# Router logits from the unnormed residual rows, as rows of tokens, in a two-block transformer kernel

## The chip, the cores and the metric

One Trainium2 chip, one NeuronCore of it, one launch. The metric is the device time of the launch in microseconds (us), lower is better. The engines are TensorE (PE in the profile, its weight loads PEld), VectorE (DVE), ScalarE (ACT), GpSimd (POOL) and SyncE (SP), which issues most of the transfers.

## The reference, cut to what matters

Two transformer blocks on 1,024 tokens of width 1,024, all in float32. The change lies in the second block, between the attention's output projection and the experts:

```
def rmsnorm_2(x, g):
    r = xf * lax.rsqrt(jnp.mean(xf * xf, axis=-1, keepdims=True) + EPS)
    return (r * g.astype(jnp.float32)).astype(x.dtype)
def modulate(h, shift, scale):
    return h * (1 + scale) + shift

x = x + gt1 * (jnp.concatenate([att, conv], axis=-1) @ w_out[l])
h2 = modulate(rmsnorm_2(x, g_ffn[l]), sh2, sc2)
x = x + gt2 * expert_choice_ffn(h2, w_router[l], w_gate[l], w_up[l], w_down[l])

def expert_choice_ffn(h, w_router, w_gate, w_up, w_down):
    aff = jax.nn.softmax((h @ w_router).astype(jnp.float32), axis=-1)
    g, idx = lax.top_k(jnp.swapaxes(aff, 1, 2), cap)
    xs = jax.vmap(lambda hb, ib: hb[ib])(h, idx)
    a = jnp.einsum('becd,edf->becf', xs, w_gate)
    u = jnp.einsum('becd,edf->becf', xs, w_up)
    y = jnp.einsum('becf,efd->becd', jax.nn.silu(a) * u, w_down) * g[..., None]
```

There are 16 experts; each takes its 128 best tokens. The router product may be taken either on h2, or on x with the norm's gain folded into the router's weights, multiplied by the row's inverse root afterwards, with the shift's own product added.

## The kernel before, in words

Every engine has a program of its own, written out by hand; semaphores hold them together, and an engine works strictly down its program. Activations lie transposed: 128 partitions are features, 8 slices (k) make the width, tokens run along the row. `xT` is the residual x, `hT` is h2. Tokens are worked in two halves of 512.

The output projection (`output_part2`, PE) has 16 parts, called part 0 to 15 here: parts 0 to 7 give the eight feature slices of the first half, 8 to 15 those of the second. A part is 24 matmuls of 512 columns (three products for each of eight k), and its weights come over ACT (`weight_high`, L1537) and POOL (`weight_low`, L2656), two parts ahead at most. DVE adds each part into xT (`gated`, L2426). ACT squares the slices and DVE adds the squares (`squares`, `sums`, L1939). Then PE sums over partitions (`mean`, L682), ACT takes the root, DVE inverts it (L1951) and lays it on a diagonal (L1952), PE spreads it over all partitions (`spread`, L689) and ACT copies it out (L1375). Norm 12 is that of the first half, norm 13 that of the second.

With the spread inverse root, DVE makes hT (`scaled`, L2433) and ACT adds the shift (`shift`, L1683). Only then do the logits follow: `logits` (L1203) with experts as rows, a copy out by ACT, `logit_rows` (L1211) to turn them into rows of tokens, softmax on DVE and ACT (`affinity`). For the first half this stands between the parts of the second half of the projection, for the second half behind them.

In the same stretch 16 row tiles (xT and hT of 128 tokens each, turned by PE into rows, `row_turn`, L1194) go over PSUM and ACT (`row_out`, L1824) into two buffers `tok` and from there by SP to DRAM (`store_row`), where the experts' rows are gathered later. Row tiles 0 to 3 are xT and 4 to 7 hT of the first half, 8 to 11 xT and 12 to 15 hT of the second.

Behind the second half's affinities DVE picks the 128 best tokens of every expert (L2473 to L2501: 16 rounds of MAX8 and MATCH_REPLACE8, merges, counting; its end is called "positions done"). PE meanwhile multiplies the second gate (L1253, weights `in_w_ada` in slots 8 to 11), then broadcasts positions (L1260) with matmuls whose result nobody reads between them (`fill`, L1271); DVE and ACT count indices; GpSimd gathers rows; and with x_lo (L2527) ready, PE begins the experts (L1292 to L1294), three products each for 24 slices of weights for every expert. SP streams 12 MB of weights for each expert through 12 slots.

SP too works in order: behind the last part it loads the first expert's gate weights (4 MB), stores rows 8 and 9, then waits for hT of the second half, loads the second gate's weights and stores rows 10 to 15.

Of the kernel before, what the change touches and what calls it, by code (L numbers as in the profile page):

```python
# [56 lines left out]
def bass_two_blocks(nc, T):  # L57
# [3 lines left out]
    with ExitStack() as ctx:  # L61
# [120 lines left out]
        tok = [view(34, ROW), view(38.5, ROW)]  # L182
# [4 lines left out]
        lgT = view(43, S)[0:NE]  # L187
        hT = view3(144, KT, S)
        posbf = view(140, 512)[0:NE].bitcast(BF16)
        wr = view(32, KT * NE).rearrange("p (k e) -> p k e", k=KT)  # L190
        cntj = view(192, S)
# [6 lines left out]
        silu_b = view3(48, KT, P)  # L198
# [28 lines left out]
        sden = tiny[:, 456:460]  # L227

# [65 lines left out]
        s_rope = sem("rope1_loaded")  # L294
# [43 lines left out]
        s_rp = sem("rope2_loaded")  # L338
# [4 lines left out]
        s_lgc = sem("logits_copied")  # L343
        s_lg = sem("logits_computed_or_in_rows")
# [3 lines left out]
        s_tkst = [sem("rows_stored0"), sem("rows_stored1")]  # L348
# [6 lines left out]
        s_sb = sem("silu_columns_ready")  # L355
# [121 lines left out]
        def row_bank(j):  # L477

            return (4 if j < 8 else 0) + 2 * (j % 2)
# [14 lines left out]
        def _(sp):  # L494
# [100 lines left out]
            for g, src in enumerate(IN2):  # L595
# [4 lines left out]
                if g == 0:  # L600
                    sp.wait_ge(s_alo, 2 * FT)
                    sp.dma_start(rope2, T["rope2"]).then_inc(s_rp, 16)
            out2 = T["w_out2"].rearrange("p (g n) -> p g n", n=ITEM)
            def store_row(j):

                h, t = row_tile(j)
                sp.wait_ge(s_rte, j + 1)
                dst, n = (h_d, ROW) if h else (acc_d, D)
                sp.dma_start(dst[t * P:(t + 1) * P, :], tok[j % 2][:, 0:n]).then_inc(s_tkst[j % 2], 16)
# [22 lines left out]
            expert_weights(0, 0)  # L632
            for j in range(8, 10):
                store_row(j)
# [3 lines left out]
            for j in range(10, 2 * NT):  # L638
                store_row(j)
            sp.dma_start(gt2B, T["b_ada_2"][:, 5 * D:6 * D].to_broadcast([P, D])).then_inc(s_late, 16)  # L640
            sp.dma_start(g_fin, T["g_final_2"].rearrange("(a d) -> a d", a=1).to_broadcast([P, D])).then_inc(s_late, 16)
            for b in range(2):
                sp.wait_ge(s_tkst[b], 16 * NT)
            expert_weights(1, 0, None, range(2))
            sp.wait_ge(s_g2, 1)
            expert_weights(1, 0, None, range(2, 4))
            sp.wait_ge(s_gat[0], 16)
# [23 lines left out]
        def _(pe):  # L671
# [511 lines left out]
            def row_turn(j):  # L1183
# [3 lines left out]
                if 2 <= j < 8 or j >= 10:  # L1187
                    pe.wait_ge(s_rte, j - 1)
                if j == 1:
                    pe.wait_ge(s_rs, 13)  # L1190
                if j == 5:
                    pe.wait_ge(s_aff, 1)
# [4 lines left out]
            def logits(half):  # L1197

                pe.wait_ge(s_rte, 4 + 4 * half)
                pe.wait_ge(s_late, 16)  # L1200
                for k in range(KT):
                    pe.wait_ge(s_hb, (3 + half) * KT + k + 1)
                    m = pe.matmul(ps[0:NE, 7, :], wr[:, k, :], hT[:, k, half * HALF:(half + 1) * HALF], start=(k == 0), stop=(k == KT - 1))  # L1203
                m.then_inc(s_lg, 1)

            def logit_rows(half):

                pe.wait_ge(s_lgc, half + 1)
                for i in range(4):
                    t = 4 * half + i  # L1210
                    m = pe.transpose(ps[:, 6, i * NE:(i + 1) * NE], lgT[:, t * P:(t + 1) * P], ident[0:NE, 0:NE])  # L1211
                m.then_inc(s_lg, 1)
# [4 lines left out]
            output_part2(KT + 1, {2: lambda: spread(12)})  # L1217
            for i in range(2):
                output_part2(KT + 2 + i, {1: lambda: row_turn(2 * i), 5: lambda: row_turn(2 * i + 1)})
            output_part2(KT + 4, {0: lambda: logits(0), 6: lambda: logit_rows(0)})  # L1220
            output_part2(KT + 5, {5: lambda: row_turn(4)})
            output_part2(KT + 6, {1: lambda: row_turn(5), 5: lambda: row_turn(6)})
            output_part2(KT + 7, {1: lambda: row_turn(7)})
# [20 lines left out]
            for j in range(12, 2 * NT):  # L1244
                row_turn(j)

            pe.wait_ge(s_sb, 1)
# [1617 lines left out]
```

## Time and profile before

| | |
|---|---|
| time, median of 3 runs | 2595.23 us (2590.98 to 2603.85) |
| span of the profiled execution | 2589.8 us |
| its own time | not shown apart from the span; the lowest of the three runs is 1.2 us longer than the span |
| PE busy | 2447.2 us, 94% of the span |
| DVE, ACT, POOL busy | 1600.7, 1254.2 and 685.6 us |
| mean granted TensorE clock | 0.980 |
| moved from and to HBM | 361.6 and 21.05 MB |

A row of the timeline begins with the start in us from the span's start and the time taken in us; then the engine, the line of the code, the operation and its operands. What stands in square brackets is idle time of the engine ahead of it, and what ended that. A float32 matmul leaves two records, a transpose one. A row of the chain of waits has a start, a length and what the chain ran over.

### The profile page before, as it was taken

How to read it: one execution, taken by the hardware profiler on the slowest of the kernel's cores; microseconds unless marked ns; L12 is line 12 of the kernel's file. 1: busy time of each engine (PE TensorE's matmuls, PEld its weight loads, DVE VectorE, ACT ScalarE, POOL GpSimd, SP SyncE). 2: the span in 40 equal slices, each digit the busy share in tenths (PEclk: the TensorE clock that was granted, in tenths of full speed). 3: DMA queues.
4: the chain of work that ended last, by engine and by line, in shares of the span. 5: the costliest groups of instructions: out<-in, count | busy, mean ns of one | idle time of the engine just before them, and what ended most of it. 6: DMA issues, size and time to landing. Idle time of an engine off the chain costs nothing.

```text
span 2589.8 us, 32555 instructions
## 1 busy us (share of the span) xinstructions
PE 2447.2 (94%) x11378; PEld 1909.0 (74%) x11378; DVE 1600.7 (62%) x2439; ACT 1254.2 (48%) x1852; POOL 685.6 (26%) x396
## 2 busy tenths in 40 slices
PE   8999899999999999989999899989997999999996
PEld 5787567777778877877778777766763888888884
DVE  5032887756643347664533634588346999999997
ACT  4122554434443322443333421277344888888886
POOL 1222100113434467334456322121220110111100
PEclk9999999999999999999999999999998999999998
DMA  7100000022222263212222211000138999999995
GB/s 278 49 33 17 34 1 1 1 114 82 81 82 97 97 227 146 79 68 97 97 98 97 82 65 49 33 1 1 66 104 314 402 387 393 391 386 390 395 376 219
DMA packets 86599, 384.03 MB, mean 148 GB/s; under 512 B 7980, under 2 KB 9180, under 8 KB 71520
## 3 DMA queue, kind: packets, MB, share of 16 engines
q1 hardware_dynamic: 81744, 365.25, 37.0%
q0 software_dynamic: 4752, 17.43, 2.5%
q8 instruction: 61, 1.00, 0.2%
q14 instruction: 42, 0.34, 0.0%
HBM read 361.60 MB, written 21.05 MB: 148 GB/s over the span
## 4 chain that ended last, share of the span: by engine, by line
PE 65%; issue 16%; DVE 7%; POOL 7%; ACT 3%; DMA 1%; POOLq 0%; SPq 0%; DVEq 0%; ACTq 0%
PE ps L947 7%; PE ps L949 7%; PE ps L948 7%; PE ps L1292 7%; PE ps L1294 7%; PE ps L1293 7%; POOL w_lo L2656 5%; PE ps L756 3%; POOL a_lo L2660 2%; PE ps L902 2%; PE ps L826 2%; PE ps L828 2%; PE ps L827 2%; PE ps L748 2%; PE ps L1142 2%
## 5 line engine op out<-in xcount | busy, mean ns | idle before, releaser
L2656 POOL TENSOR_TENSOR w_lo<-arena,w_hi 128x1024 fp32r<-128x1024 f32 x188 | 459.4, 2444 | 757.4 <-ACT w_hi L1537 753.2
L2532 DVE TENSOR_TENSOR e_lo<-arena,e_hi 128x1024 fp32r<-128x1024 f32 x384 | 454.0, 1219 | 44.1 <-ACT e_hi L1864 32.3
L1864 ACT ACTIVATE e_hi<-arena 128x1024 fp32r<-128x1024 f32 x384 | 404.0, 1061 | 101.7 <-PE ps L1294 101.7
L1537 ACT ACTIVATE w_hi<-arena 128x1024 fp32r<-128x1024 f32 x188 | 198.4, 1055 | 367.8 <-PE ps L949 367.8
L947 PE MATMUL ps<-h_hi,w_hi 128*128 128x512 f32 x848 | 341.5, 403 | 20.2 <-POOL w_lo L2656 6.7
L948 PE MATMUL ps<-h_lo,w_hi 128*128 128x512 f32 x848 | 335.3, 395 | 0.0
L949 PE MATMUL ps<-h_hi,w_lo 128*128 128x512 f32 x848 | 335.3, 395 | 0.0
L947 PEld LDWEIGHTS ps<-h_hi,w_hi 128*128 128x128 f32 x848 | 162.4, 192 | 65.1 <-issue 27.1
L1292 PE MATMUL ps<-e_hi,x_hi 128*128 128x512 f32 x512 | 202.2, 395 | 3.1 <-DVE x_lo L2527 2.8
L1294 PE MATMUL ps<-e_lo,x_hi 128*128 128x512 f32 x512 | 199.4, 390 | 0.0
L1293 PE MATMUL ps<-e_hi,x_lo 128*128 128x512 f32 x512 | 199.3, 389 | 0.0
L949 PEld LDWEIGHTS ps<-h_hi,w_lo 128*128 128x128 f32 x848 | 162.2, 191 | 35.2
L948 PEld LDWEIGHTS ps<-h_lo,w_hi 128*128 128x128 f32 x848 | 162.6, 192 | 33.5 <-issue 1.2
L2223 DVE SCALAR_TENSOR_TENSOR arena<-ps,cols,arena 128x511 f32<-128x511 f32 x88 | 63.8, 746 | 194.2 <-ACT arena L1623 194.2
L947 PE MATMUL ps<-a_hi,w_hi 128*128 128x512 f32 x352 | 140.5, 399 | 8.5 <-POOL a_lo L2660 4.8
L948 PE MATMUL ps<-a_lo,w_hi 128*128 128x512 f32 x352 | 137.9, 392 | 0.0
L949 PE MATMUL ps<-a_hi,w_lo 128*128 128x512 f32 x352 | 137.8, 391 | 0.0
L1623 ACT ACTIVATE arena<-ps,cols 128x512 f32<-128x512 f32 x88 | 63.7, 774 | 137.2 <-PE ps L949 136.3
L1939 DVE TENSOR_TENSOR arena<-arena 128x512 f32<-128x512 f32 (+2 forms) x85 | 84.8, 998 | 71.0 <-ACT arena L1364 66.9
L2761 POOL DMA_INDIRECT residual_rows<-arena,tiny x15 | 27.3, 1822 | 358.7 <-DVE arena L2539 358.7
L1292 PEld LDWEIGHTS ps<-e_hi,x_hi 128*128 128x128 f32 x512 | 96.2, 188 | 22.5 <-DVE x_lo L2527 3.0
L1294 PEld LDWEIGHTS ps<-e_lo,x_hi 128*128 128x128 f32 x512 | 96.1, 188 | 20.2
(372 smaller groups left out, 5068.8 us busy)
## 6 DMA issues: line engine op xcount, KB each, us to landing
arena<-in_w_up SPq DMA_DIRECT2D x108, 1024.0 KB, 5.8
arena<-in_w_down SPq DMA_DIRECT2D x86, 1024.0 KB, 7.1
arena<-in_w_gate SPq DMA_DIRECT2D x64, 1024.0 KB, 9.2
arena<-in_w_in SPq DMA_DIRECT2D x18, 1024.0 KB, 4.7
arena<-in_w_out SPq DMA_DIRECT2D x16, 1024.0 KB, 4.8
arena<-in_w_ada SPq DMA_DIRECT2D x12, 1024.0 KB, 12.7
arena<-in_w_ada SPq DMA_DIRECT2D x24, 512.0 KB, 6.6
routed_rows<-arena SPq DMA_DIRECT2D x8, 520.0 KB, 2.6
```

The costliest lines, as they stand in the source:

```text
L756: i = pe.matmul(ps[:, value_bank(w, isdense(w)), 0:HD], probsT[w % 2][:, j * P:(j + 1) * P], group(w)[2](w % 8, j), start=(j == 0), stop=( ...
L947: pe.matmul(out, w_hi[:, q, w], hi, start=start, stop=False)
L948: pe.matmul(out, w_hi[:, q, w], lo, start=False, stop=False)
L949: return pe.matmul(out, w_lo[:, q, w], hi, start=False, stop=stop)
L1292: pe.matmul(out, hi[:, k, :], e_hi[:, r, w], start=(k == 0), stop=False)
L1293: pe.matmul(out, lo[:, k, :], e_hi[:, r, w], start=False, stop=False)
L1294: m = pe.matmul(out, hi[:, k, :], e_lo[:, r, w], start=False, stop=(k == KT - 1))
L1537: act_e.activation(w_hi[:, q, :], slot[c][:, q * D:(q + 1) * D], ACT.Copy).then_inc(s_whi, 1)
L1864: act_e.activation(e_hi[:, (2 * sl + a) % RING, :], slot[sl][:, a * D:(a + 1) * D], ACT.Copy).then_inc(s_ehi, 1)
L1939: v.tensor_tensor(sm[:, 0:n], sm[:, 0:n], sqs[k % 2][:, 0:n], ALU.add).then_inc(s_add, 1)
L2532: v.tensor_tensor(e_lo[:, r, :], slot[sl][:, a * D:(a + 1) * D], e_hi[:, r, :].bitcast(F32), ALU.subtract).then_inc(s_elo, 1)
L2656: gp.tensor_tensor(w_lo[:, q, :], slot[c][:, q * D:(q + 1) * D], w_hi[:, q, :].bitcast(F32), ALU.subtract).then_inc(s_wlo, 1)
```

## The change

The logits no longer wait for h2. The router's weights are multiplied by the norm's gain once (`wr_scaled`). For the first half, `first_logits` stands inside part 9: eight matmuls give the shift's own product (one row, spread over all partitions), and 32 give logits as rows of tokens (xT as the stationary side, 16 columns of weights). For the second half `second_logits(k)` multiplies slice k of four token tiles as soon as `gated` has made it, into a place of its own for every k; DVE adds the eight places, multiplies by the inverse root (one number for each row), adds the shift (`affinity_shifted`). DVE then builds the diagonal of norm 13. The second half's hT is made by GpSimd (times the inverse root) and ACT (gain and shift). Rows use three `tok` buffers; row tiles 0 to 7 share one PSUM place. `second_gate` reads a broadcast of the gate's input instead of `silu_b`, and half of it stands in the place of the `fill` matmuls. SP's order of loads and stores behind the last part is new.

On PE, from the start of part 10 to the first half's logits, the parts' other matmuls left out. Before:

```order
L947 MATMUL ps<-o_hi,w_hi 128x512 [waits tile_evacuated_dve,weight_low_ready]
...
L1194 MATMUL ps<-const,arena 128x128 x8
...
L1194 MATMUL ps<-const,arena 128x128 [waits inverse_root_ready]
L1194 MATMUL ps<-const,arena 128x128 x7
...
L1203 MATMUL ps<-arena 16x512 [waits late_params_loaded,row_tile_evacuated,shifted,tile_evacuated_dve,weight_low_ready]
```

The same engine from part 9 to part 10 afterwards (the parts' own matmuls left out):

```order
L1207 MATMUL ps<-arena,tiny 128x16 [waits router_weights_scaled]
L1207 MATMUL ps<-arena,tiny 128x16 x7
L1216 MATMUL ps<-arena 128x16 [waits tile_evacuated_act,tile_evacuated_dve]
L1216 MATMUL ps<-arena 128x16 x31
...
L1200 MATMUL ps<-const,arena 128x128 x8
...
L1226 MATMUL ps<-arena 128x16 [waits logits_shifted,tile_evacuated_dve]
L1226 MATMUL ps<-arena 128x16 x3
...
L1200 MATMUL ps<-const,arena 128x128 [waits row_tile_evacuated]
```

The logits of the first half have moved from the head of part 12 into part 9, a piece of the second half's stands in part 10, and row tile 1 now waits until ACT has taken row tile 0 out.

On PE behind the last part, up to the transposes that DVE's choice of tokens waits for (L682 mean, L689 spread, L1238 the transposes). Before:

```order
L682 MATMUL ps<-const,arena 128x1 [waits squares_summed,row_tile_evacuated]
...
L689 MATMUL ps<-arena,const 128x128 [waits inverse_root_on_diagonal]
...
L1203 MATMUL ps<-arena 16x512 [waits shifted,late_params_loaded,row_tile_evacuated]
L1203 MATMUL ps<-arena 16x512 [waits shifted] x7
...
L1211 MATMUL ps<-const,arena 128x16 [waits logits_copied]
...
L1238 MATMUL ps<-const,arena 128x128 [waits affinity_done]
```

Afterwards (L688 is the mean, L695 the spread, L1200 a row tile, L1251 the transposes):

```order
L1226 MATMUL ps<-arena 128x16 [waits tile_evacuated_act]
...
L688 MATMUL ps<-const,arena 128x1 [waits squares_summed]
...
L695 MATMUL ps<-arena,const 128x128 [waits inverse_root_on_diagonal]
...
L1200 MATMUL ps<-const,arena 128x128 x8
L1251 MATMUL ps<-const,arena 128x128 [waits affinity_done]
```

The logits and their turning have left the stretch between the spread and the transposes; a row tile still stands there.

On SP, behind the last part. Before (L609 stores a row tile):

```order
L629 DMA arena<-in_w_gate 128x2x1024 x3
L609 DMA residual_rows<-arena 128x1024 [waits row_tile_evacuated] x2
L637 DMA arena<-in_w_ada 128x2x1024 [waits shifted]
L637 DMA arena<-in_w_ada 128x2x1024 x3
L609 DMA routed_rows<-arena 128x1040 [waits row_tile_evacuated] x4
```

Afterwards (L612 stores a row tile):

```order
L612 DMA residual_rows<-arena 128x1024 [waits row_tile_evacuated]
L632 DMA arena<-in_w_gate 128x2x1024
...
L632 DMA arena<-in_w_up 128x2x1024
L646 DMA arena<-in_w_ada 128x2x1024 [waits shifted]
L612 DMA routed_rows<-arena 128x1040 [waits row_tile_evacuated]
L646 DMA arena<-in_w_ada 128x2x1024
```

Every store now stands between two loads, and half of the gate weights stand behind the store of row tile 8.

The diff, cut to its core:

```diff
-        tok = [view(34, ROW), view(38.5, ROW)]
+        tok = [view(34, ROW), view(38.5, ROW), view(43, ROW)]
@@ PE
-                if 2 <= j < 8 or j >= 10:
+                if 1 <= j < 8:
+                    pe.wait_ge(s_rte, j)
+                if j >= 10:
                     pe.wait_ge(s_rte, j - 1)
+            def first_logits():
+                logits_shift()
+                pe.wait_ge(evv, T_OUT2 + 4)
+                pe.wait_ge(eva, T_OUT2 + 4)
+                for i in range(4):
+                    for k in range(KT):
+                        m = pe.matmul(ps[:, 7, i * NE:(i + 1) * NE], xT[:, k, i * P:(i + 1) * P], wr_scaled[:, k, :], start=(k == 0), stop=(k == KT - 1))
                 m.then_inc(s_lg, 1)
+            def second_logits(k):
+                pe.wait_ge(eva if k % 2 else evv, T_OUT2 + 4 + k // 2 + 1)
+                if k == 0:
+                    pe.wait_ge(s_rm, 1)
...
-            output_part2(KT + 1, {2: lambda: spread(12)})
+            output_part2(KT + 1, {2: lambda: spread(12), 5: first_logits})
-            output_part2(KT + 4, {0: lambda: logits(0), 6: lambda: logit_rows(0)})
+            output_part2(KT + 4, {3: lambda: second_logits(2)})
...
+            for k in range(6, KT):
+                second_logits(k)
+            mean(13)
...
             row_turn(8)
-            pe.wait_ge(s_rte, 8)
-            mean(13)
             spread(13)
             row_turn(9)
-            logits(1)
-            row_turn(10)
-            logit_rows(1)
-            row_turn(11)
...
+            second_gate(range(4))
...
-            fill(1)
+            second_gate(range(4, 5))
             pe.wait_ge(s_cna, 1)
             positions(3, 6)
-            fill(1)
+            second_gate(range(5, 6))
...
@@ ACT
             root(13)
+            act_e.activation(apad[:, 0:1], epst, ACT.Exp)
+            router_exp(1)
+            spread(13)
             row_out(8)
             row_out(9)
-            spread(13)
-            shift_half(1, range(KT))
+            for k in range(KT):
+                act_e.wait_ge(s_hp, k + 1)
+                act_e.activation(hT[:, k, hi], hT[:, k, hi], ACT.Identity, bias=mod[:, 24 + k, 0:1], scale=gsc[:, 2, k:k + 1]).then_inc(s_hb, 1)
+                if k in (2, 5):
+                    row_out(10 + k // 3)
@@ DVE
             scaled(0, rs, range(4))
+            affinity_shifted(0)
             gated(KT + 1)
             scaled(0, rs, range(4, KT))
...
-            scaled(1, inverse(13), range(KT))
...
+            inverse_root(13)
+            affinity_shifted(1)
+            on_diagonal(13)
             affinity(1)
...
@@ GpSimd
+            gp.wait_ge(s_rs, 14)
+            for k in range(KT):
+                gp.tensor_tensor(hT[:, k, HALF:S], xT[:, k, HALF:S], NORM_AT[13][2], ALU.mult).then_inc(s_hp, 1)
```

## Rows read from the trace of the kernel before

**Rows 1.** Experts' stretch: us; busy PE, PEld, DVE, ACT, POOL; clock; DMA share; GB/s

```profile
2145.00:2320.00 175.00, 175.00 (x807) 142.68 (x806) 162.40 (x150) 144.22 (x145) 21.71 (x25) 1.00 1.02 388
```

**Rows 2.** Waits, 2005 to 2560 us: who, for whom, us in all, times, longest

```profile
ACT e_hi L1864 <- PE ps L1294: 100.8, 318, 4.3
```

**Rows 3.** The chain of waits, 1870 to 2012 us

```profile
1887.71 0.87 PE ps L1194 x8
...
1901.64 3.11 issue
1904.76 8.57 PE ps L1203 x16
...
1950.52 9.58 PE ps L1203 x16
...
1964.14 7.25 DMA residual_rows<-arena
...
1976.64 15.43 PE ps L1253 x32
```

**Rows 4.** Timeline of PE: first records of parts 9, 10, 11, of positions, of experts

```profile
1880.51 0.39 PE L947 MATMUL ps<-o_hi,w_hi 128*128 128x512 f32 x1
...
1886.86 0.39 PE L947 MATMUL ps<-o_hi,w_hi 128*128 128x512 f32 x1
...
1894.10 0.39 PE L947 MATMUL ps<-o_hi,w_hi 128*128 128x512 f32 x1
...
1992.00 1.46 PE L1260 MATMUL ps<-arena,maskbf 16*128 16x512 bf16 x6
...
2004.93 0.50 PE L1292 MATMUL ps<-e_hi,x_hi 128*128 128x512 f32 x1 [2.79 <-DVE x_lo L2527]
```

**Rows 5.** Timeline of ACT: row tiles 0 and 1 taken out

```profile
1893.79 1.92 ACT L1824 ACTIVATE arena<-ps 128x1024 f32<-128x1024 f32 x2
```

**Rows 6.** Timeline of DVE from the last part to positions done

```profile
1939.56 0.75 DVE L2426 SCALAR_TENSOR_TENSOR arena<-ps,tiny,arena 128x512 f32<-128x512 f32 x1 [2.41 <-PE ps L949]
...
1943.46 0.18 DVE L1951 RECIPROCAL tiny<-tiny 128x4 f32<-128x4 f32 x1 [1.50 <-ACT tiny L1371]
1943.67 0.69 DVE L1952 SCALAR_TENSOR_TENSOR arena<-tiny,const 128x512 f32<-128x512 f32 x1
...
1961.51 0.23 DVE L2440 TENSOR_REDUCE tiny<-ps 128x4 f32<-128x64 f32 x1 [4.61 <-PE ps L1211]
1961.77 0.22 DVE L2441 TENSOR_TENSOR tiny<-ps,tiny 128x64 f32<-128x64 f32 x1
...
1963.77 0.42 DVE L2473 COPY arena<-ps 128x256 f32<-128x256 f32 x1 [0.53 <-PE ps L1238]
1964.23 0.43 DVE L2476 MAX8 arena<-arena 128x8 f32<-128x256 f32 x1
...
1989.44 1.27 DVE L2501 SCALAR_TENSOR_TENSOR arena<-arena,tiny 16x1024 bf16<-16x1024 f32 x1
```

**Rows 7.** Busy time in stretches of 2 us, columns as in the first group

```profile
1946.00:1948.00 2.00, 1.29 (x7) 0.88 (x5) 0.00 (x0) 0.68 (x1) 0.00 (x0) 0.50 1.03 420
...
1976.00:1978.00 2.00, 1.36 (x2) 0.84 (x3) 1.83 (x7) 0.54 (x1) 0.00 (x0) 0.50 0.98 393
```

**Rows 8.** GpSimd on 128x512: count, ns min/median/max, first and last start

```profile
L2660 POOL TENSOR_TENSOR a_lo<-arena,a_hi x44: 1263/1356/2267, 891.3 to 1428.4; 128x512 fp32r<-128x512 f32 x44
```

**Rows 9.** Stores of xT's row tiles, issue to landing

```profile
DMA to landing us min/median/max: 2.6/7.1/10.5
```

**Rows 10.** Timeline: a GpSimd product, DVE's sum of squares beside it, and alone

```profile
1905.57 2.35 POOL L2656 TENSOR_TENSOR w_lo<-arena,w_hi 128x1024 fp32r<-128x1024 f32 x1 [6.45 <-ACT w_hi L1537]
...
1906.04 2.42 DVE L1939 TENSOR_TENSOR arena<-arena 128x512 f32<-128x512 f32 x1 [5.71 <-ACT arena L1364]
...
1932.83 0.69 DVE L1939 TENSOR_TENSOR arena<-arena 128x512 f32<-128x512 f32 x1 [2.05 <-ACT arena L1364]
```

**Rows 11.** The page's costliest groups: busy us, mean ns of one, idle before

```profile
L947 PEld LDWEIGHTS ps<-h_hi,w_hi 128*128 128x128 f32 x848 | 162.4, 192 | 65.1 <-issue 27.1
```

More of the change, by code:

```diff
@@ L347, in bass_two_blocks @@
         s_aff = sem("affinity_done")
-        s_tkst = [sem("rows_stored0"), sem("rows_stored1")]
+        s_tkst = [sem(f"rows_stored{b}") for b in range(3)]
         s_at = sem("affinity_transposed")
@@ L477, in row_bank, with rows_kept @@
         def row_bank(j):
-            return (4 if j < 8 else 0) + 2 * (j % 2)
+            return 4 if j < 8 else 2 * (j % 2)
+        def rows_kept(b):
+            return 16 * len(range(b, 2 * NT, 3))
         def row_tile(j):
@@ L631, in _ @@
             sp.wait_ge(tps, 2 * (T_OUT2 + 8))
-            expert_weights(0, 0)
-            for j in range(8, 10):
-                store_row(j)
+            expert_weights(0, 0, None, range(2))
+            store_row(8)
+            expert_weights(0, 0, None, range(2, 3))
+            store_row(9)
+            expert_weights(0, 0, None, range(3, 4))
+            store_row(10)
+            expert_weights(1, 0, None, range(2, 3))
+            store_row(11)
+            expert_weights(1, 0, None, range(3, 4))
             sp.wait_ge(s_hb, 5 * KT)
@@ L1243, in _, with second_gate @@
             m.then_inc(s_at, 1)
[L1244 removed]
+            for j in range(10, 2 * NT):
                 row_turn(j)
[L1247 to L1255 removed]
+            def second_gate(ks):
+                for k in ks:
+                    if k % 2 == 0:
+                        loaded("gate2", 8 + k // 2, 0)
+                    for c in range(2):
+                        m = pe.matmul(ps[:, 2 + c, :], scT[:, k, 0:1].to_broadcast([P, P]), slot[8 + k // 2][:, (k % 2) * D + c * 512:(k % 2) * D + (c + 1) * 512],
+                                      start=(k == 0), stop=(k == KT - 1))
+                    if k == KT - 1:
+                        m.then_inc(s_g2, 1)
+            pe.wait_ge(s_rte, 2 * NT)
+            second_gate(range(4))
             def positions(e, bank):
@@ L1266, in _ @@
             pe.wait_ge(s_cnt, 1)
-            def fill(n):
-                for _ in range(n):
-                    pe.matmul(ps[:, 4, :], con("mean"), const[:, 0:512], start=True, stop=True)
-            fill(1)
+            second_gate(range(4, 5))
             pe.wait_ge(s_cna, 1)
             positions(3, 6)
-            fill(1)
+            second_gate(range(5, 6))
             pe.wait_ge(s_cnt, 2)
             positions(4, 0)
-            fill(2)
+            second_gate(range(6, 7))
             pe.wait_ge(s_cna, 2)
@@ L1283, in _ @@
             positions(6, 0)
-            fill(1)
+            second_gate(range(7, 8))
             def item(n, k, hi, lo, bank):
@@ L1900, in _ @@
             count(6, 0)
-            for b in range(2):
-                act_e.wait_ge(s_tkst[b], 16 * NT)
+            for b in range(3):
+                act_e.wait_ge(s_tkst[b], rows_kept(b))
             columns(0, 0)
```

128 lines of the change are left out of this document (61 added, 67 removed).

## The prediction

> **What bounds the kernel now.** I read four views in this order. The busy times of the experts' stretch show PE busy for the whole of it, at full clock [rows 1], and the waits there show ACT waiting for PE far more than for weights [rows 2]: from the first expert's matmul on, PE sets the pace and nothing that comes earlier shortens it. So the change is worth what it does to the start of that stretch, 2004.93 us [rows 4]. The chain of waits then shows what leads there [rows 3]: the first half's logits (8.57 us, behind 3.11 us without work), the second half's (9.58 us), a row buffer waiting 7.25 us for its store, the second gate (15.43 us), and positions at 1992.00. Beside it the timeline of DVE runs from the last part (L2426 at 1939.56) to the choice of tokens (L2473 at 1963.77) and to positions done (1989.44 + 1.27 = 1990.71) [rows 6]. Two chains therefore end almost together: DVE's choice of tokens at 1990.7, and PE's second gate at 1992.0. A change must shorten both.
>
> **The change part by part.** Times are those of the profiled execution, whose span is 2589.8 us, 5.4 us under the median of 2595.23; I carry the difference over to the median unchanged.
>
> A, the projection's second half, on PE, which works there without a pause. Out go the logits and the wait ahead of them, 3.11 + 8.57 = 11.7 us [rows 3], and the turning of the logits, some 0.5 us, so 12.2 us. In come first_logits, 40 small matmuls with 128 columns of weights, two records each. The nearest row is a row tile, eight records with 128 columns of weights in 0.87 us [rows 3]; 80 records are 8.7 us. Where weight loads do not overlap at all it is more (rival 3). Then second_logits, eight records each, six times inside the parts. Part 10 has two such groups and takes 1894.10 - 1886.86 = 7.24 us where 24 matmuls alone take 5.44 (0.227 us apart), so 0.90 us each, 5.4 us. Last comes a new wait: row tile 1 is turned only when ACT has taken out row tile 0. In ACT's program that stands behind the shift of the first half's last four slices, which DVE now scales only after affinity_shifted(0), which waits for first_logits. In the trace, counted from the end of part 9 (1886.86), DVE and ACT come to row tile 0's end at about 1894.75 [rows 4, 5], 7.9 us later, and that order is kept. PE needs 5.2 us from there to row tile 1 (three slices of 0.68, one row tile, one logits group, two slices more). PE waits 2.7 us. The weights' producers and the squares stand behind the same ACT instructions, but have two parts' lead. Sum: 8.7 + 5.4 + 2.7 - 12.2 = +4.6 us; the last part ends at 1944.1 where it ended at 1939.5. Bounds: -1 (no new wait, records at the pace of the fastest groups) to +15 (rival 3).
>
> B, from the last part to DVE's choice of tokens. Root and inversion stay as they are: 1943.64 is 4.1 us behind the last part [rows 6]. Out go spread copy, eight scalings, shifts, second logits, their copy and turning. In come, on DVE: the sum over eight places, a reduction of 512 columns from PSUM to 64. The trace has none; below lies the 64-column one at 0.23 us, above L2426 (512 columns from PSUM) at 0.75 us, which has the same reading, so 0.75. Then four operations of 64 columns, 0.26 us from start to start [rows 6], 1.0 us; the diagonal, 0.69 us. That is 6.6 us behind the last part. The softmax's rest (0.9 us on DVE) runs beside PE's spread and the row tile behind it. These two and the transposes cost 2.6 us at full clock. The clock was at half (0.50 granted) in 1946 to 1948, 6.5 us behind the last dense matmuls [rows 7], and PE has as little to do here, so I take some 4.3 us. The choice starts 10.9 us behind the last part, at 1955.0 instead of 1963.77: 8.8 us earlier. At full clock it would be 1953.3.
>
> C, choice to positions done: 1990.71 - 1963.77 = 26.94 us, unchanged; positions done at 1982.0. GpSimd now multiplies eight slices of 512 columns beside it, 1.26 us each at the least [rows 8], from about 1953 to 1963.5. DVE then runs only MAX8 and MATCH_REPLACE8. I take no cost for it, and price the opposite as rival 2.
>
> D, rows and second gate. hT's second half ends 0.7 us of ACT behind GpSimd's last slice, at 1964.2. Then four row tiles: PE at half clock 1.85 us each, ACT 1.25 us. Row tile 15 needs the buffer of 12, whose store stands behind loads; such stores landed after 7.1 us at the median [rows 9]. Row tile 12 is stored at 1967.4, lands at 1974.6, and row tile 15 is out at 1975.9. (Before: 1976.55. The better order of scaling goes into the slower GpSimd and the loads between the stores.) The first half of second_gate then takes 16 records. In the trace 32 take 15.43 us [rows 3], the first ones at half clock [rows 7], so with four at 0.85 and twelve at 0.43 us, 8.5 us: positions start at 1984.4, not at 1982.0. This chain now ends last, by 2.4 us.
>
> E, from positions to the experts. Before 2004.93 - 1992.00 = 12.9 us, with ten idle records in it. Now 16 records of the second gate stand there, six more at 0.43 us, of which 1.4 us are not hidden: ACT's counting had been last before, by about that much less. So 14.3 us, and the first expert starts at 1998.7, 6.2 us earlier. The transfers behind it (the first down weights wait for the second gate, as before) have 20 us in hand. The addition of the gate's bias moves behind part_low on DVE, 1.2 us beside PE's first expert.
>
> Sum: 2595.2 - 6.2 = **2589 us**.
>
> **The rivals.** 1, *neither the clock nor the row chain costs what I take*: B at full clock, and row tile 15 and the gate's weights come early enough. Then positions start with positions done, 1980.3, the experts at 1994.6, 10.3 us earlier: 2585. For it: the choice has more time than the row chain if stores land in 2.6 us [rows 9]. Against it: transfers run at 420 GB/s there [rows 7], and the change puts a load ahead of every store.
>
> 2, *GpSimd stops DVE's choice of tokens, and the kernel is slower*. A sum of squares on DVE takes 0.69 us alone and 2.42 us when it starts 0.47 us into a GpSimd product: it ends 0.54 us behind that one's end [rows 10]. So DVE is held there until GpSimd is done. If MAX8 and MATCH_REPLACE8 were held likewise, each of eight products would cost DVE 1.3 us: 10.4 us, positions done at 1992.4, experts at 2006.7, 1.8 us later: 2597. It decides once it costs more than 8.6 us (2.4 us that D leaves and the 6.2 gained). Against it: the held rows have two inputs from memory, MAX8 has one. The Trainium skill, SBUF — State Buffer, section "SBUF: two separate sides", says that the pair of ports which VectorE and GpSimd share is locked for a whole instruction, and that only VectorE instructions in a two-port mode or with two such inputs take it; by that, MAX8 is not held and this rival falls. The rows of the sum of squares agree (2.42 against 0.69 us); no row here shows MAX8 beside GpSimd.
>
> 3, *the change doesn't bring the start of the experts forward*: the small matmuls run at the pace of their weight loads one by one, 0.19 us a record [rows 11], where the row tiles' records take 0.11. Then first_logits takes 15.2 us, each second_logits 1.5, A is +14.8 and everything behind moves by 10.2: 2599. Half of that gives 2594, no difference.
>
> **How the numbers follow.** My forecast (gain 2 to 8 us) has 0.52, rival 1 0.22, rival 2 0.13, rival 3 with its half 0.10, and 0.03 something that no row shows. The shown runs lie 4 us below and 9 above their median, so a median may move 3 us by itself. The range goes from rival 1 less 3 us, 2582, to rival 2 or 3 with 3 us, 2600. A measurement of this kernel can tell about 0.5%, 13 us, from no change. None of the cases reaches that by its own price: rival 1 with a lucky median or a better A does, 0.12; slower by so much needs rivals 2 and 3 together, 0.04; 0.84 is within.
>
> **What would show it.** In the changed kernel's profile: first_logits some 9 us long in part 9; PE waiting some 3 us ahead of row tile 1; the last part at 1944; the choice of tokens at 1955; MAX8 still 0.43 us while GpSimd works (if 1 to 2 us, rival 2); positions behind the second gate's first half, at 1984; PE's first expert matmul at 1999 with PE busy throughout behind it. I am wrong if the experts' stretch itself changes length, if PE waits for weights in it, or if the last part moves by more than 10 us.

## The result

The changed kernel takes 2601.72 us (median of 20 runs, 2597.05 to 2607.81), the kernel before 2593.51 us in the runs beside it (20 runs, 2589.09 to 2603.85): a ratio of 1.0034, 95% interval 1.0026 to 1.0043. It is slower by some 8 us where 6 us less were forecast. That lies inside the 0.5% within which the prediction spoke of no change, but the interval lies wholly above 1, and the time lies 1.7 us above the range. The profiled spans are 2598.1 and 2589.8 us.

The changed kernel's timeline of DVE from the last part to positions done, whose lines answer to [rows 6] (columns as there):

```profile
1950.93 0.75 DVE L2445 SCALAR_TENSOR_TENSOR arena<-ps,tiny,arena 128x512 f32<-128x512 f32 x1 [3.36 <-PE ps L955]
...
1954.98 0.69 DVE L2463 TENSOR_REDUCE tiny<-ps 128x64 f32<-128x512 f32 x1
...
1961.61 0.43 DVE L2508 COPY arena<-ps 128x256 f32<-128x256 f32 x1 [3.47 <-PE ps L1251]
1962.07 0.43 DVE L2511 MAX8 arena<-arena 128x8 f32<-128x256 f32 x1
...
1987.28 1.27 DVE L2536 SCALAR_TENSOR_TENSOR arena<-arena,tiny 16x1024 bf16<-16x1024 f32 x1
```

And its timeline of GpSimd, the eight products for hT:

```profile
1960.14 9.88 POOL L2768 TENSOR_TENSOR arena<-arena 128x512 f32<-128x512 f32 x8 [21.10 <-ACT arena L1387]
```

The last part is added in at 1950.93, 11.4 us later than before. From there the choice of tokens takes only 10.7 us to start (24.2 before), so it starts 2.2 us earlier, and positions are done at 1988.55. But positions don't start then. The chain of waits in the changed kernel, which answers to [rows 3], tells why (start, length, what it ran over; L1207 is the shift's own product, L1216 the first half's logits, L1226 a piece of the second half's, L695 the spread, L1266 the second gate, L1277 positions, L1304 the experts):

```profile
1884.34 1.69 PE ps L1207 x16
1886.03 12.57 PE ps L1216 x64
1898.60 0.61 PE ps L953
1899.21 0.43 PE ps L954
...
1916.54 0.80 PE ps L1226 x8
...
1957.36 2.09 PE ps L695 x8
...
1965.67 7.78 DMA residual_rows<-arena
...
1974.14 4.05 DMA routed_rows<-arena
1978.20 5.58 issue
...
1984.96 9.37 PE ps L1266 x16
1994.33 0.55 PE ps L1277 x2
...
2009.33 0.50 PE ps L1304
```

Two things are to be seen. First_logits takes 14.3 us: its first 16 records go at 0.106 us each, the next 64 take 0.196 us each on average, and the projection's own matmuls behind them (one record each) 0.43 us where they took 0.23. And at the other end the row buffers and then the second gate end last, at 1994.33, 5.8 us behind positions done.

The stretches of 2 us in the changed kernel say what changed in the middle of first_logits (columns as in [rows 1] and [rows 7]: length, busy time of the five engines, granted clock, DMA share, GB/s):

```profile
1884.00:1886.00 2.00, 2.00 (x20) 1.96 (x18) 2.00 (x4) 1.77 (x3) 0.00 (x0) 1.00 0.00 0
1886.00:1888.00 2.00, 2.00 (x17) 2.00 (x16) 0.18 (x1) 0.94 (x2) 0.00 (x0) 0.77 0.00 0
1888.00:1890.00 2.00, 2.00 (x11) 2.00 (x11) 0.00 (x0) 0.00 (x0) 0.00 (x0) 0.50 0.04 8
...
1902.00:1904.00 2.00, 2.00 (x7) 1.51 (x6) 1.33 (x3) 1.06 (x1) 0.14 (x1) 0.50 0.00 0
1904.00:1906.00 2.00, 2.00 (x14) 1.79 (x13) 2.00 (x2) 0.72 (x1) 2.00 (x1) 0.96 0.00 0
```

The granted clock falls from 1.00 to 0.50 (2.4 to 1.2 GHz) between 1886 and 1888, in the midst of the narrow matmuls, and is back only at 1904, behind dense ones. By the profile's count PE is busy for all of it. The Trainium skill, TensorE: Matmul & The Clock Gate, section "Why this matters for your kernels", warns of idle gaps between bursts as what brings the clock down; here it fell without any that the profile shows, and the measurement decides.

### Where the 8 us are

The start of the projection lies between 1826.3 and 1834.6 us in the thirteen profiled executions shown here, although the work ahead of it is the same. So times are counted from the projection's first matmul (1830.44 before, 1829.83 in the changed kernel), as differences of starts in the timelines. "Last part" is the start of DVE's adding-in of part 15, "choice" the start of its choice of tokens. "Turn" is the turning of the second expert's gathered rows, the first point of the experts' steady run; the ratio is that of the timed runs to the kernel before, timed beside them.

| kernel | last part | choice | positions start | first expert | turn | ratio (95% interval) |
|---|---|---|---|---|---|---|
| before | 109.1 | 133.3 | 161.6 | 174.5 | 185.5 | 1 |
| changed | 121.1 | 131.8 | 164.4 | 179.5 | 192.1 | 1.0034 (1.0026 to 1.0043) |
| split | 123.0 | 134.4 | 167.8 | 182.9 | 195.5 | 1.0032 (1.0020 to 1.0044) |
| filled | 123.2 | 134.7 | 168.0 | 183.1 | 195.7 | 1.0038 (1.0025 to 1.0050) |
| rows4 | 122.8 | 134.2 | 164.4 | 181.8 | 195.2 | 1.0031 (1.0020 to 1.0042) |
| sp_order | 121.0 | 131.7 | 160.9 | 175.9 | 188.6 | 1.0016 (1.0005 to 1.0027) |
| gate_tail | 118.7 | 129.2 | 163.2 | 176.6 | 187.6 | 1.0025 (1.0013 to 1.0036) |
| slices | 116.6 | 127.2 | 160.8 | 175.9 | 188.5 | 1.0009 (0.9998 to 1.0020) |
| slicesB | 112.4 | 123.8 | 157.3 | 172.4 | 185.0 | 0.9997 (0.9987 to 1.0007) |
| all3 | 112.4 | 123.6 | 153.6 | 167.9 | 178.9 | 0.9970 (0.9959 to 0.9981) |
| all4 | 112.4 | 123.7 | 150.7 | 168.0 | 179.0 | 0.9963 (0.9950 to 0.9976) |
| all5 | 112.4 | 123.8 | 150.8 | 168.0 | 179.0 | 0.9968 (0.9957 to 0.9979) |
| all3f | 112.4 | 122.9 | 152.0 | 167.9 | 179.2 | 0.9962 (0.9948 to 0.9975) |

Of the changed kernel's loss, 5.0 us stand at the first expert and 6.6 at the turn; behind that the two kernels run alike up to the last expert. There another 2.3 us appear, in the profiled execution, as more of the last matmuls run at half clock. The same stretch of 10 us near the end, before and then changed:

```profile
2560.00:2570.00 10.00, 9.40 (x42) 7.46 (x40) 7.03 (x8) 8.96 (x13) 0.00 (x0) 1.00 0.35 143
```

```profile
2560.00:2570.00 10.00, 7.63 (x22) 5.93 (x21) 3.01 (x3) 2.68 (x3) 0.00 (x0) 0.51 0.97 389
```

From the turning of the first expert's activations (some 18 us behind "turn") to the end the thirteen profiles take 556.0 to 558.3 us with the same work. All3, which contains the change, takes 556.1, sp_order and rows4 556.7 and slicesB 558.3, so these 2.3 us are not tied to the change; how often the timed runs of either kernel lose them isn't shown. A single profiled span can't tell 8 us here; the medians can.

The distances are steadier than the spans, but not exact. Changed, rows4, sp_order and gate_tail run the same code up to the last part and reach it at 118.7 to 122.8. First_logits' records slowed after some 27 of 80 in three of them (14.1 to 14.3 us in all), but only after some 52 in gate_tail (11.7 us); in rows4 four more matmuls ran at half clock behind the wait for row tile 1. The five profiles from slicesB on, which have no such row of 80, all show 112.4. So among the kernels with the long row, 2 to 4 us in the first column say nothing by themselves.

### The profile page after: what moved, and what is told of

The parts are those of the page before. It is cut to its first block, busy times and chain, and to the rows that moved or that the text cites. A ratio compares the mean times of both kernels' runs of the same rounds, so it can differ in the third digit from the quotient of the medians.

```text
span 2598.1 us, 32749 instructions
## 1 busy us (share of the span) xinstructions
PE 2458.4 (95%) x11472; PEld 1935.3 (74%) x11472; DVE 1597.0 (61%) x2430; ACT 1254.5 (48%) x1850; POOL 696.1 (27%) x404
## 4 chain that ended last, share of the span: by engine, by line
PE 65%; issue 16%; DVE 7%; POOL 7%; ACT 3%; DMA 1%; POOLq 0%; SPq 0%; DVEq 0%; ACTq 0%
PE ps L953 7%; PE ps L955 7%; PE ps L954 7%; PE ps L1304 7%; PE ps L1306 7%; PE ps L1305 7%; POOL w_lo L2691 5%; PE ps L762 3%; POOL a_lo L2695 2%; PE ps L908 2%; PE ps L832 2%; PE ps L834 2%; PE ps L833 2%; PE ps L754 2%; PE ps L1148 2%
## 5 line engine op out<-in xcount | busy, mean ns | idle before, releaser
L953 PEld LDWEIGHTS ps<-h_hi,w_hi 128*128 128x128 f32 x848 | 161.6, 191 | 62.4 <-issue 23.5
L1304 PE MATMUL ps<-e_hi,x_hi 128*128 128x512 f32 x512 | 202.9, 396 | 2.8 <-DVE x_lo L2559 2.5
L2242 DVE SCALAR_TENSOR_TENSOR arena<-ps,cols,arena 128x511 f32<-128x511 f32 x88 | 63.8, 746 | 192.1 <-ACT arena L1635 192.1
L1304 PEld LDWEIGHTS ps<-e_hi,x_hi 128*128 128x128 f32 x512 | 96.6, 189 | 22.3 <-DVE x_lo L2559 2.7
## 6 DMA issues: line engine op xcount, KB each, us to landing
arena<-in_w_ada SPq DMA_DIRECT2D x12, 1024.0 KB, 14.1
```

What stands on the lines that cost most here:

```text
L953: pe.matmul(out, w_hi[:, q, w], hi, start=start, stop=False)
L1304: pe.matmul(out, hi[:, k, :], e_hi[:, r, w], start=(k == 0), stop=False)
```

## The experiments

All start from the changed kernel. The theory: first_logits lost its time to the granted clock, which falls because PE does narrow matmuls alone; then the row buffers' stores, then the pieces of the second gate cost what is lost behind. The rival for the first: narrow matmuls run at the pace of their weight loads one by one, wherever they stand (the prediction's rival 3, whose price, 15.2 us, is nearly what first_logits took).

### split: pieces of 16 records

```diff
-output_part2(KT + 1, {2: lambda: spread(12), 5: first_logits})
+output_part2(KT + 1, {2: lambda: spread(12), 3: logits_shift, **{4 + i: (lambda i=i: first_logits(i)) for i in range(4)}})
```

> The changed kernel with the first half's logits cut into five pieces of 16 records, each between three slices of part 9 (the shift's product ahead of slice 3, token tiles 0 to 3 ahead of slices 4 to 7); nothing else is changed. Theory 1, the clock: in the changed kernel the granted clock fell to half 3.3 us into first_logits, and only there did a record go from 0.106 us (shift's product, 16 in 1.69) to 0.19. With dense matmuls between the pieces the clock stays at 1.00 from 1880 to 1905, the 80 records take 8.5 us instead of 14.3, the matmuls behind them 0.23 instead of 0.43 us, and the last part ends at 1943 instead of 1950.9. The time falls by some 7 us against the changed kernel, to a ratio of 1.0005 to before. Rival 3 of the prediction, weight loads one by one: a record takes 0.19 us wherever it stands, the 80 take 14 to 15 us, the last part stays at 1950 to 1951, the ratio at 1.003.

Nothing gained: 1.0032. The stretches of 2 us in split, where the first two pieces (from 1880.04 and 1882.52) and the third (from 1885.75) stand:

```profile
1882.00:1884.00 2.00, 2.00 (x18) 1.87 (x17) 1.38 (x3) 2.00 (x4) 0.00 (x0) 1.00 0.00 0
1884.00:1886.00 2.00, 2.00 (x9) 1.71 (x9) 0.00 (x0) 0.13 (x1) 0.00 (x0) 0.53 0.04 8
```

The clock fell all the same, at 1884, with three dense matmuls (0.7 us) between the pieces. The two pieces ahead of the fall took 1.69 and 1.80 us, the three behind it 3.23 us each, 13.2 us in all. So the expectation of a held clock was wrong and the time came out much as the rival said, but the record's price again changed with the clock. It needed a run that holds the clock.

### filled: the same place, with dense work between

```diff
 for k in range(KT):
     m = pe.matmul(ps[:, 7, i * NE:(i + 1) * NE], xT[:, k, ...], wr_scaled[:, k, :], ...)
+    if k % 4 == 3 and i * KT + k < 4 * KT - 1:
+        pe.matmul(ps[:, 5, :], con("mean"), const[:, 0:512], start=True, stop=True)
```

(And two in the shift's product; nobody reads the results.)

> The changed kernel with its whole first_logits in the old place, and one dense matmul of 512 columns (weights of ones' mean, result unused, two records, 0.46 us) put behind every eight of its 80 narrow records, nine in all. This adds work that nobody needs. Theory (the clock falls because PE does only narrow matmuls there, and the records then take 0.19 us because of the clock): if 0.46 us of dense work for each 0.85 us of narrow work is enough, the clock stays at 1.00, a narrow record takes 0.10 to 0.11 us, and the stretch takes 8.5 + 4.1 = 12.6 us, less than the 14.3 without the added work; the matmuls behind it run at 0.23 us. If it isn't enough (pieces of 16 with 0.7 us between weren't), the clock falls inside and the stretch takes 16 to 20 us. Rival (weight loads one by one): the narrow records keep 0.19 us while the clock is at 1.00, 19 us in all.

The chain of waits in filled, two of the ten groups (L1218 narrow, L1220 dense):

```profile
1890.17 0.80 PE ps L1218 x8
1890.97 0.95 PE ps L1220 x2
1891.92 0.80 PE ps L1218 x8
1892.72 0.95 PE ps L1220 x2
```

And one of its stretches of 2 us:

```profile
1890.00:1892.00 2.00, 2.00 (x14) 1.51 (x13) 0.00 (x0) 0.00 (x0) 0.00 (x0) 1.00 0.00 0
```

The clock is 1.00 in every stretch from 1874 to 1908, and all ten groups of eight narrow records take 0.80 us, 0.10 a record, 8.0 us in all. This settles it against the rival: a record takes 0.10 us at full clock and 0.20 at half. Its weight load does last 0.19 us at full clock, but these loads overlap and start 0.11 us apart; at half clock they start 0.21 us apart. Whether the loads or something else set the pace at a given clock was not tested. An added matmul took 0.95 us, not the 0.46 of the expectation, so the stretch took 16.6 us; the clock then fell in the wait for row tile 1 (2.57 us), and the kernel gained nothing.

### slices and slicesB: eight records at a time

Slices makes the first half's logits like the second half's, slice by slice, in the projection's first half:

```diff
+output_part2(3, {2: lambda: logits_shift(range(4)), 5: lambda: logits_shift(range(4, KT))})
+output_part2(4, {2: lambda: logits(0, 0), 5: lambda: logits(0, 1)})
+output_part2(5, {2: lambda: logits(0, 2), 5: lambda: logits(0, 3)})
+output_part2(6, {3: lambda: logits(0, 4)})
...
-output_part2(KT + 1, {2: lambda: spread(12), 5: first_logits})
+output_part2(KT + 1, {2: lambda: spread(12)})
```

> The changed kernel with the first half's logits made like the second half's: slice by slice, eight records of four token tiles, each slice in a part of the projection's first half as soon as it is added in (parts 4 to 8), the shift's product in two pieces of eight in part 3; DVE sums eight places for both halves. Times are counted from the projection's first matmul, since its start differs by up to 5 us between the profiled executions: the last part was added at 109.1 us before, 121.1 in the changed kernel, 123.0 with pieces of 16. Theory (pieces of 16 between three dense matmuls still let the clock fall; eight records between six or more dense matmuls don't, as second_logits shows): the granted clock is 1.00 up to the last part, the 80 records take 8.0 to 8.5 us in all, a record 0.10, and the last part is added at 113 to 114. The time falls by 6 to 8 us against the changed kernel, to a ratio of 1.000 to 1.001. Rival (the records wait for their weight loads wherever they stand, 0.19 us each): 15 us for the 80, the last part at 119 to 121, ratio 1.003.

SlicesB also turns row tiles 1 and 3 one place later, with ScalarE's takings-out moved to fit:

```diff
-for i in range(2):
-    output_part2(KT + 2 + i, {1: lambda: row_turn(2 * i), 3: lambda: logits(1, i), 5: lambda: row_turn(2 * i + 1)})
-output_part2(KT + 4, {3: lambda: logits(1, 2)})
+output_part2(KT + 2, {1: lambda: row_turn(0), 5: lambda: logits(1, 0)})
+output_part2(KT + 3, {1: lambda: row_turn(1), 3: lambda: logits(1, 1), 5: lambda: row_turn(2)})
+output_part2(KT + 4, {1: lambda: row_turn(3), 4: lambda: logits(1, 2)})
```

> As the run of slices, and row tiles 1 and 3 of the first half are turned one place later (in parts 11 and 12 instead of 10 and 11), so that PE doesn't wait for ScalarE between row tiles 0 and 1, which share a PSUM place. If that wait is real (1.8 us in the changed kernel, 2.7 predicted), the last part comes 2 to 3 us earlier than in slices, at 110.5 to 111.5 us from the projection's start, and the ratio is lower by 0.001. If PE then waits elsewhere (for weights that ScalarE makes later, or at the next row tile), the last part stays within 1 us of slices.

Slices: the chain of waits has every group at 0.80 us, at full clock:

```profile
1854.56 0.80 PE ps L1218 x8
1857.55 0.80 PE ps L1218 x8
```

The ratio is 1.0009, 6.5 us less than the changed kernel, as expected. But the last part comes at 116.6, not 113 to 114. With PE earlier, its wait for row tile 0 has grown to 3.50 us, and the clock falls in it (stretches of 2 us in slices):

```profile
1900.00:1902.00 2.00, 0.43 (x2) 0.00 (x0) 1.69 (x3) 2.00 (x4) 0.00 (x0) 1.00 0.00 0
1902.00:1904.00 2.00, 0.07 (x1) 0.08 (x2) 0.00 (x0) 1.87 (x3) 0.00 (x0) 0.89 0.00 0
1904.00:1906.00 2.00, 2.00 (x9) 2.00 (x10) 0.00 (x0) 0.07 (x1) 0.00 (x0) 0.50 0.69 246
```

SlicesB brings the wait to 0.78 us (timeline of PE) and the last part to 112.4, 4.1 us earlier, more than the 2 to 3 expected, since the half clock behind the wait goes too (and still 1 us behind the 110.5 to 111.5 that were named):

```profile
1904.52 1.09 PE L1200 MATMUL ps<-const,arena 128*128 128x128 f32 x8 [0.78 <-ACT arena L1828]
```

Its ratio, 0.9997, is that of no change: with the first half's logits cheap, the change no longer loses, and what the choice gains is still given back behind: the first expert starts only 2.1 us earlier than before.

### rows4 and sp_order: what the second gate waits for

Rows4 has a fourth buffer:

```diff
-tok = [view(34, ROW), view(38.5, ROW), view(43, ROW)]
+tok = [view(34, ROW), view(38.5, ROW), view(43, ROW), view(192, ROW)]
```

> The changed kernel with a fourth row buffer (and nothing else but the waits that go with it). Theory: positions start at 1994.3, 5.8 us behind positions done (1988.55), because row tile 15 waits for the store of row tile 12 and that for those of 10 and 7, 8 to 10 us each. With four buffers row tile 15 waits for the store of 11 only (issued 1969.35, some 8 us): it is out near 1979 instead of 1984.9, the second gate starts near 1980, and positions start when they are done or a little behind, 1988.6 to 1990. 4 to 5 us less than the changed kernel, a ratio of 1.0017 to before. Rival: the second gate's own weights (four loads of 1 MB, each between two stores) are then last: positions start at 1992 or later, the gain is 2 us or less, the ratio 1.0025 to 1.0035.

Sp_order loads the gate weights first and moves loads away from the stores:

```diff
-expert_weights(0, 0, None, range(2))
+expert_weights(0, 0)
 store_row(8)
-expert_weights(0, 0, None, range(2, 3))
+ada2(2)
 store_row(9)
-expert_weights(0, 0, None, range(3, 4))
+ada2(3)
 store_row(10)
-expert_weights(1, 0, None, range(2, 3))
 store_row(11)
-expert_weights(1, 0, None, range(3, 4))
 sp.wait_ge(s_hb, 5 * KT)
-for i in range(4):
-    sp.dma_start(slot[8 + i]..., wga[i][:, :, 5 * D:6 * D]).then_inc(wl[8 + i], 16)
-    store_row(12 + i)
+ada2(0)
+store_row(12)
+ada2(1)
+for j in range(13, 2 * NT):
+    store_row(j)
+expert_weights(1, 0, None, range(2, 4))
```

(`ada2(i)` is the load of the second gate's slot 8 + i.)

> The changed kernel with another order on SP behind the last part: all four gate loads first, two of the second gate's four loads between stores 8, 9 and 10, the other two ahead of stores 12 and 13, the two early loads of up weights behind the last store. Theory: stores land after 7 to 8 us because a load of 1 MB stands ahead of nearly each; with fewer of them, and with the transfers that idle from 1957 to 1961 at work on gate weights, row tile 15 is out some 4 us earlier (near 1981), positions start near 1990: 4 us less than the changed kernel, a ratio of 1.002 to before. Rival: the bytes are the limit there (1.0 of the DMA engines' share from 1968 to 1992), the order only decides which is late: less than 2 us, a ratio of 1.003.

Timeline of PE in rows4, the second gate and the first turning:

```profile
1983.96 9.36 PE L1266 MATMUL ps<-arena,tiny 128*128 128x512 f32 x16 [4.99 <-DMA arena<-in_w_ada]
...
2007.14 1.09 PE L1313 MATMUL ps<-const,arena 128*128 128x128 f32 x8 [2.14 <-DMA arena<-routed_rows,tiny]
```

Row tile 15 is out 28.4 us behind the last part instead of 34.0, as expected, but then the gate waits for its own weights and the first turning for the gathered rows: the rival's case, 1.0031. In sp_order:

```profile
1977.54 9.67 PE L1271 MATMUL ps<-arena,tiny 128*128 128x512 f32 x16 [4.01 <-ACT arena L1836]
1987.14 1.46 PE L1282 MATMUL ps<-arena,maskbf 16*128 16x512 bf16 x6
```

Positions start 39.8 us behind the last part instead of 43.3, and the ratio falls to 1.0016. The order of the transfers was worth 3.5 us. The buffer alone brought positions 1.8 us nearer to the last part (41.5 instead of 43.3), but the first expert 0.6 us farther from it (59.0 instead of 58.4).

### gate_tail: the second gate in smaller pieces

```diff
-second_gate(range(4))
+second_gate(range(8))
...
-second_gate(range(4, 5))
+second_gate(range(8, 9))
...
 turn_rows(0, 0)
+second_gate(range(13, 16))
```

(The range now counts pieces of 512 columns, two for each old step; between the broadcasts stand pieces 8, 9, 10 to 11 and 12.)

> The changed kernel with the second half of second_gate taken by 512 columns: 1, 1, 2 and 1 pieces of two records between the broadcasts of positions (as many as fill had), and three pieces behind the first turning of gathered rows, where PE waits for x_lo. Theory: from the start of positions to the first expert it takes 15.0 us because four records (1.91 us) stand in each gap where two (1.1 us) stood, and the experts' first 3.3 us then run at half clock because PE idles 2.45 us ahead of them. With this order 12.5 to 13 us, and at 1.00 from the first expert on: 3 to 4 us less than the changed kernel, a ratio of 1.002 to before. Rival: ScalarE's counting and splitting of weights (2.2 us for each position) is the bound there anyway: 14 us or more, and only the half clock goes, 1.4 us, a ratio of 1.003.

Timeline of PE in gate_tail:

```profile
1997.54 0.60 PE L1277 MATMUL ps<-arena,maskbf 16*128 16x512 bf16 x2
1998.07 1.12 PE L1266 MATMUL ps<-arena,tiny 128*128 128x512 f32 x2
...
2005.25 2.74 PE L1266 MATMUL ps<-arena,tiny 128*128 128x512 f32 x6
2007.87 0.50 PE L1304 MATMUL ps<-e_hi,x_hi 128*128 128x512 f32 x1
```

From positions to the first expert 13.4 us (15.1 in the changed kernel), and from there to the turn 11.0 (12.6), at full clock: 3.3 us, as expected in sum, though the first part was to take 12.5 to 13. The ratio, 1.0025, agrees with that within its interval, but doesn't stand clear of the changed kernel's.

### all3, all4, all5, all3f: the parts together

All3 is slicesB with sp_order and gate_tail, all4 has the fourth buffer as well.

> slicesB with the edits of gate_tail and sp_order. If the parts add up: last part at 111 us from the projection's start, DVE's choice 10.7 later, positions 39.8 behind the last part (sp_order's distance) at 151, the first gathered rows turned 9.8 later (gate_tail's distance), the first expert at 164 to 166, where it was 174.5 before: 9 to 10 us less, a ratio of 0.996 to 0.997. If the transfers are the limit between last part and positions (they move 410 GB/s there, whatever their order), positions come later than 42 us behind the last part and the ratio is 0.998 or more.

> all3 with the fourth row buffer. In rows4 alone row tile 15 was out 1979.1 instead of 1983.9, but the second gate then waited 5 us for its own weights, whose loads stood between the stores. With sp_order's loads the weights are there earlier: if the row buffers are still what positions wait for in all3, positions start with positions done, 1 to 2.5 us earlier than in all3, ratio lower by 0.0005 to 0.001. If the second gate's weights are last, the same time as all3.

All3 is faster than both kernels: 0.9970 (0.9959 to 0.9981), some 8 us less than before, at the upper end of what was expected. The first expert comes at 167.9, not at 164 to 166: the last part is 1.4 us later than expected, positions start 41.2 us behind it instead of 39.8, and the first turning 10.7 us behind them instead of 9.8. The chain of waits in all3 shows what is last now, the second gate and then the gathering of rows:

```profile
1972.41 9.93 PE ps L1268 x16
...
1985.36 7.60 DMA arena<-routed_rows,tiny
1993.01 1.09 PE ps L1315 x8
```

In all4 positions start with positions done (150.7 and 150.6), as expected, yet the first expert is no earlier, since the clock is at half from 1987 to 1997. Two tries to hold it with matmuls whose result nobody reads:

```diff
-second_gate(range(8))
+second_gate(range(4))
+fill(2, 0)
+second_gate(range(4, 8))
```

That is all5, from all4 (`fill` is the dense matmul of the kernel before); all3f, from all3:

```diff
+for _ in range(4):
+    pe.matmul(ps[:, 6, :], con("mean"), const[:, 0:512], start=True, stop=True)
 pe.wait_ge(s_rte, 2 * NT)
 second_gate(range(8))
```

> all4 with two dense matmuls whose result nobody reads in the second gate's wait for its weights, ahead of positions. In all4 positions start with positions done (150.7 us from the projection's start), but from 1986 to 1997 the clock is at half, a piece of the second gate takes 1.92 instead of 0.95 us, and the first expert is no earlier than in all3 (168.0 against 167.9). If the idle 2.1 us ahead is what lets the clock fall, the clock holds, positions to first expert take 13.5 to 14.3 us as in all3, the first expert comes at 164.5 to 165, and the ratio is 0.001 lower than all4's. If it falls anyway, the same time as all4.

> all3 with four dense matmuls whose result nobody reads in PE's wait (4.0 us) for row tile 15, ahead of the second gate. In all3 the clock falls in that wait and the second gate's first eight pieces take 9.9 us instead of 7.7, so positions start 3.1 us behind positions done. If the dense matmuls hold the clock, positions start 1 to 1.5 us behind positions done, 1.5 to 2 us earlier than in all3, the ratio 0.0007 lower. If they only delay the gate (four take 3.8 us at full clock, 7.7 at half), positions start 3 us later than in all3.

All5 is the second case: with the clock at 1.00 from 1972 to 1984 it still fell behind a wait of 1.04 us and one of 0.52. Timeline of PE in all5:

```profile
1982.75 1.46 PE L1286 MATMUL ps<-arena,maskbf 16*128 16x512 bf16 x6 [1.04 <-DVE arena L2545]
1984.74 2.07 PE L1268 MATMUL ps<-arena,tiny 128*128 128x512 f32 x2 [0.52 <-DVE arena L2556]
```

And two of its stretches of 2 us:

```profile
1982.00:1984.00 2.00, 1.25 (x6) 0.48 (x6) 1.30 (x2) 0.12 (x1) 0.00 (x0) 1.00 1.06 420
1984.00:1986.00 2.00, 1.48 (x3) 0.50 (x2) 1.72 (x5) 2.00 (x4) 0.36 (x2) 0.61 0.99 391
```

All3f starts positions 1.6 us earlier than all3 and its first expert at the same time: its clock then fell in the wait for gathered rows. The four ratios can't be told apart. What lets the clock fall in one of these stretches and not in another was not settled.

## Why the prediction was wrong, by its steps

**What bounds the kernel** held: from the turn up to the last expert before and changed run alike, and the two chains (DVE's choice; rows and second gate) were the right ones to watch.

**A failed, and decided the sign.** +4.6 us was forecast, +12.0 measured from the projection's start. By its terms: first_logits 14.3 us instead of 8.7, because its records ran at half clock from 1887 on. The projection's matmuls and one row tile behind it cost 2.7 us more at half clock, a term that the sum didn't have. Second_logits was right: 0.80 us on the chain and 0.1 us more for the matmul behind it, 5.4 us in all. The wait for row tile 1 was 1.8 us instead of 2.7 (timeline of PE):

```profile
1910.44 1.09 PE L1200 MATMUL ps<-const,arena 128*128 128x128 f32 x8 [1.81 <-ACT arena L1831]
```

So 14.3 + 2.7 + 5.4 + 1.8 - 12.2 = 12.0, in this one execution; by the same code in gate_tail A is +9.6, in rows4 +13.7, and above the forecast in each. The step that failed was the row that it took a record from: a row tile's eight records stood between dense matmuls at full clock, as do second_logits' eight, while 80 in a row were to run alone. The prediction counted on a half clock where PE idles (B, D), but not where it is busy with narrow matmuls. Without these 7.4 us the first expert would have come 2.4 us earlier than before instead of 5.0 later; in slicesB, where the half clock and most of the wait are gone, it comes 2.1 earlier.

**B was right:** 10.7 us where 10.9 were forecast; the reduction over eight places 0.69 us (0.75 taken), the spread at half clock 2.09 us. In the other profiles the distance is 10.5 to 11.5 us.

**C was right:** 1988.55 - 1961.61 = 26.94 us as before, MAX8 0.43 us beside GpSimd's eight products (9.88 us). With that rival 2 falls, as the Trainium skill, SBUF — State Buffer, section "SBUF: two separate sides", would have it.

**D was right in kind, too small.** The row chain ends last, by 5.8 us instead of 2.4: positions start 43.3 us behind the last part instead of 40.3. Row tile 15 came 2.2 us later than forecast: the sum had one store of 7.1 us in the way, while the chain ran over two, 7.8 and 4.05 us, and over 5.58 us more in which ACT idled ahead of row tile 15. The profile names no releaser for these; in rows4, with a fourth buffer, they are gone, so they were a wait for a buffer. The gate's first half took 9.4 us instead of 8.5.

**E was 0.8 us short:** 15.1 instead of 14.3. Behind it 1.6 us were lost that the sum didn't have, as the experts' first matmuls ran at half clock; gate_tail shows both.

At the first expert this makes -6.2 + 7.4 (A) + 3.0 (D) + 0.8 (E) = +5.0, which is what the timelines give.

**The rivals.** Rival 3 came nearest to the time (2599) and had a chance of 0.10, but its mechanism is not what happened: filled shows 0.10 us a record with the same weights at full clock, and second_logits took 0.90, not 1.5. Rival 1's better clock behind the last part didn't come: 0.50 from 1956 to 1962.

## What to carry to other kernels

Cost a run of narrow matmuls by the clock it will itself leave behind, not by a few such records read between dense ones: here 80 in a row took 14.3 us and slowed what came next, while the same 80 cut into eights among dense matmuls took 8 us, some 0.1 us more for the matmul behind each eight, and kept the clock at 1.00. When a change shortens one of two chains that end together, look first at what the other one waits for (here the order of loads and stores on one queue): of the 13.5 us gained ahead of the choice of tokens, 7.0 reached the first expert in the changed kernel (58.4 us behind the last part instead of 65.4), and 9.9 in all3 (55.5), where that order and the second gate's pieces were moved with it.

## What had not been expected of the hardware

The granted clock fell to 0.50 while the profile showed PE busy for 2.00 of every 2.00 us, with narrow matmuls (16 columns), in the changed kernel and, with 0.7 us of dense work behind every 16 records, in split; with 0.95 us behind every eight it stayed at 1.00 (filled).

With identical work, the distance from the turning of the first expert's activations to the end took four groups of values in thirteen profiles, 556.0 to 558.3 us, and in the two looked at (before 556.0, changed 558.3) the difference was how many of the last expert's matmuls ran at half clock.
